# Bias copies made memory to memory, and a triangular inverse on 64x64 diagonal blocks, in a two-layer hybrid encoder

**Trace summary.** How to read it: one execution, slowest core, us unless ns; L and a number is a source line. 1 busy time by engine, 2 the same in 40 slices (tenths; PEclk the granted TensorE clock), 3 DMA queues, 4 the chain that set the end, 5 groups by cost and what they waited for, 6 DMA issues and landing times.

```text
span 1579.6 us, 23933 instructions
## 1 busy us (share of the span) xinstructions
PE 1492.6 (94%) x9958; PEld 1433.3 (91%) x9958; DVE 862.2 (55%) x1016; ACT 644.5 (41%) x763; POOL 149.3 (9%) x187
## 2 busy tenths in 40 slices
PE   6989999998799899999997999999898889999997
PEld 5989999997787799999997999999787769999997
DVE  4545544876564455554454554477754644555532
ACT  4423344664332453333442343366433244433433
POOL 2100001230010200000110000112201012000000
PEclk9999999999898799999998999999898889999999
DMA  6654355441011154444565444554300203454342
GB/s 202 185 181 141 112 150 178 146 122 44 27 57 35 60 161 151 141 126 139 179 170 154 134 133 128 165 159 146 97 1 29 80 18 108 159 160 139 115 145 61
DMA packets 229349, 191.24 MB, mean 121 GB/s; under 512 B 5053, under 2 KB 226654, under 8 KB 229142
## 3 DMA queue, kind: packets, MB, share of 16 engines
q1 hardware_dynamic: 225360, 181.94, 37.6%
q0 software_dynamic: 3472, 7.98, 2.4%
q10 hardware_dynamic: 438, 0.25, 0.1%
HBM read 184.56 MB, written 5.58 MB: 120 GB/s over the span
## 4 chain that ended last, share of the span: by engine, by line
PE 80%; DVE 10%; DMA 5%; ACT 3%; issue 2%; POOL 1%; ACTq 0%; DVEq 0%; POOLq 0%
PE psum L640 19%; PE psum L641 19%; PE psum L642 19%; PE psum L700 5%; PE psum L746 4%; PE psum L747 3%; PE psum L748 3%; DVE wlo L1231 3%; DMA raw<-in_w_ffn_gate 2%; DMA raw<-in_w_ffn_up 2%; PE psum L705 2%; DVE qkv L1356 1%; ACT whi L981 1%; POOL o_lo L591 1%; PE psum L789 1%
## 5 line engine op out<-in xcount | busy, mean ns | idle before, releaser
L981 ACT ACTIVATE whi<-raw 128x2048 fp32r<-128x2048 f32 (+1 forms) x192 | 333.4, 1737 | 587.1 <-PE psum L642 514.1
L1231 DVE TENSOR_TENSOR wlo<-raw,whi 128x2048 fp32r<-128x2048 f32 (+1 forms) x192 | 399.4, 2080 | 262.1 <-ACT whi L981 261.0
L640 PE MATMUL psum<-hh,whi 128*128 128x320 f32 x1408 | 438.9, 312 | 18.5 <-DVE wlo L1231 13.7
L641 PE MATMUL psum<-hl,whi 128*128 128x320 f32 x1408 | 437.4, 311 | 0.0
L642 PE MATMUL psum<-hh,wlo 128*128 128x320 f32 x1408 | 437.3, 311 | 0.0
L640 PEld LDWEIGHTS psum<-hh,whi 128*128 128x128 f32 x1408 | 266.6, 189 | 20.5 <-DVE wlo L1231 14.8
L641 PEld LDWEIGHTS psum<-hl,whi 128*128 128x128 f32 x1408 | 266.6, 189 | 0.1
L642 PEld LDWEIGHTS psum<-hh,wlo 128*128 128x128 f32 x1408 | 266.4, 189 | 0.0
L640 PE MATMUL psum<-act_hi,whi 128*128 128x320 f32 x704 | 217.9, 309 | 0.0
L641 PE MATMUL psum<-act_lo,whi 128*128 128x320 f32 x704 | 217.4, 309 | 0.0
L642 PE MATMUL psum<-act_hi,wlo 128*128 128x320 f32 x704 | 217.4, 309 | 0.0
(11 more groups left out here) (316 smaller groups left out, 1600.4 us busy)
## 6 DMA issues: line engine op xcount, KB each, us to landing
raw<-in_w_ffn_gate SPq DMA_DIRECT2D x44, 1024.0 KB, 5.4
raw<-in_w_ffn_up SPq DMA_DIRECT2D x44, 1024.0 KB, 5.4
raw<-in_w_ffn_down SPq DMA_DIRECT2D x64, 704.0 KB, 4.8
raw<-in_w_in SPq DMA_DIRECT2D x30, 1024.0 KB, 5.3
raw<-in_w_out SPq DMA_DIRECT2D x8, 1024.0 KB, 5.1
bias_copies<-bias POOLq DMA_DIRECT2D x2, 768.0 KB, 35.9
cst<-in_consts POOLq DMA_DIRECT2D x1, 1414.0 KB, 8.8
tok<-in_x_prompt SPq DMA_DIRECT2D x2, 512.0 KB, 5.1
```

The lines of the kernel that those rows point to most:

```text
L640: pe.matmul(out, wh, hi[:, k0 + k, :], start=start and k == 0, stop=False)
L641: pe.matmul(out, wh, lo[:, k0 + k, :], start=False, stop=False)
L981: ins = A(whi[:, u % SPLIT, 0:n], raw[:, u % RAW, 0:n], ACT.Copy)
L1231: V.tensor_tensor(wlo[:, s, 0:n], raw[:, u % RAW, 0:n], whi[:, s, 0:n].bitcast(F32), ALU.subtract).then_inc(lo_done, 1)
```

**Starting point.**

| | before |
|---|---|
| profiled execution, its time / its span | 1581.41 us / 1579.6 us |
| TensorE (PE) busy | 94% |
| VectorE (DVE) busy | 55% |
| ScalarE (ACT) busy | 41% |
| 270 to 590 us: PE busy, granted clock | 294.49 of 320 us, 0.93 |
| 1050 to 1370 us: PE busy, granted clock | 295.34 of 320 us, 0.91 |
| bias_copies<-bias, 768 KB, issue to landing | 35.9 us (median of 2) |
| masking one level (L1423), one correction (L1428) | 0.69 us each on DVE |
| 270 to 590 us, PE waits for DVE Vn L1431, ACT tmp L1135, DVE Us L1431 | 5.6, 2.9, 2.5 us |

**Task.**

```python
def gdn_chunk(S, q, k, v, g, beta):
    ...
    a_low = jnp.where(strict, jnp.einsum('bhik,bhjk->bhij', kb, k) * lmask, 0.0)
    m = a_low + jnp.eye(L, dtype=jnp.float32)
    rhs = jnp.concatenate([v * beta[..., None], kb * jnp.exp(decay)[..., None]], axis=-1)
    sol = lax.linalg.triangular_solve(m, rhs, left_side=True, lower=True, unit_diagonal=True)
    ...

def band_attn_prompt(q, k, v, rel_bias):
    ...
    s = s + rel_bias.astype(f32)[:, jnp.clip(rel, -REL_CLIP, REL_CLIP) + REL_CLIP]
    ...

def run(x, pos0, use_cache):
    for l in range(DEPTH):
        x = x + 0.5 * swiglu(rmsnorm(x, norm_ffn1[l]), w_ffn1_gate[l], w_ffn1_up[l], w_ffn1_down[l])
        m, st = token_mix(rmsnorm(x, norm_mix[l]), w_in[l], ...)
        x = x + m
        x = x + 0.5 * swiglu(rmsnorm(x, norm_ffn2[l]), w_ffn2_gate[l], w_ffn2_up[l], w_ffn2_down[l])
```

**Change tried.** The bias rows are first stored to a small array in device memory (6 KB), and the 128 copies are then made from there, device memory to device memory, with one contiguous row of 6 KB per copy. Before, they were read from four SBUF partitions.

The inverse is kept for the two 64x64 diagonal blocks of a tile side by side in one buffer (`both`: `Wt` its transpose, `Wn` itself), for the levels up to 32. Each product of a level is made per block on 64 partitions, the mask is applied by VectorE as it takes Y out of PSUM, and one subtraction corrects both halves. The last level (64) makes only the off-diagonal block, and ScalarE puts the blocks together in `Vt`. The constants hold 64-wide masks in place of 128-wide ones.

```diff
-    for s in (1, 2, 4, 8, 16, 32, 64):
-        j, q = i[:, None], i[None, :]
-        parts[f"level{s}"] = ((j // (2 * s) == q // (2 * s)) & (j // s % 2 == 0) & (q // s % 2 == 1)).astype(f)
+    j, q = i[:, None] % HB, i[None, 0:HB]
+    parts["block_ident"] = (j == q).astype(f)
+    parts["level1"] = ((j // 2 == q // 2) & (j % 2 == 0) & (q % 2 == 1)).astype(f)
+    for s in (2, 4, 8, 16, 32):
+        parts[f"below{s}"] = ((j // (2 * s) == q // (2 * s)) & (j // s % 2 == 1) & (q // s % 2 == 0)).astype(f)
...
+        bias_row = nc.dram_tensor("bias_row", (H, 384), F32, kind="Internal")
         bias_copies = nc.dram_tensor("bias_copies", (P, H, 384), F32, kind="Internal")
...
-        B.append(dict(U=square(B[1]["U"], 0, DEC), Us=square(B[1]["U"], half, DEC), Vn=square(B[1]["Us"], 0, DEC),
-                      Ysb=square(B[1]["Us"], half, DEC), lm=square(B[1]["lm"], 0, DEC),
-                      aT=square(B[1]["lm"], half, DEC), vb=B[1]["Vn"], kt=B[1]["Ysb"], Vt=square(rn[:, :, :], 0, DEC)))
+        B.append(dict(U=square(B[1]["U"], 0, DEC), Us=square(B[1]["U"], half, DEC), Vn=B[1]["Us"],
+                      Ysb=square(rn[:, :, :], 0, DEC), lm=square(B[1]["lm"], 0, DEC),
+                      aT=square(B[1]["lm"], half, DEC), vb=B[1]["Vn"], kt=B[1]["Ysb"], Vt=None))
+
+        def both(Vn, L):
+            v = Vn.rearrange("p h l -> p (h l)").rearrange("p (a h l) -> p a h l", a=2, h=H)
+            return v[0:L, 0], v[0:L, 1]
+
+        def halves(L):
+            return [slice(HB * c, HB * c + HB) for c in range(L // HB)]
+
         eD = square(tmp[:, 6:8, :])
 
         vn = B[0]["U"]
@@ -353,6 +360,7 @@
         state_loaded = sem("state_loaded")
         cache_loaded = sem("cache_loaded")
         row_loaded = sem("row_loaded")
+        row_stored = sem("row_stored")
         copies_stored = sem("copies_stored")
         bias_loaded = sem("bias_loaded")
         stored = sem("stored")
...
-                pool.dma_start(bias_copies.rearrange("p h x -> h p x"), row[:, None, :].to_broadcast([H, P, 384])
+                pool.dma_start(bias_row[:, :], row[:, :]).then_inc(row_stored, 16)
+                pool.wait_ge(row_stored, (layer + 1) * 16)
+                me.do(idle(5))
+                pool.dma_start(bias_copies.rearrange("p h x -> p (h x)"), bass.AP(bias_row, 0, [[0, P], [1, H * 384]])
                                ).then_inc(copies_stored, 16)
                 pool.wait_ge(copies_stored, (layer + 1) * 16)
                 me.do(idle(5))
...
-                            wait_drained(pool, ("Zt", 1, LEVELS[1][-1]))
+                            wait_drained(pool, ("Z", 1, LEVELS[1][-1]))
+                            pool.wait_ge(S["assembled"], 2)
+                        if t == 2:
+                            bi = square(bi, 0, DEC)
+                        else:
+                            me.do(pool.memset(B[t]["Vt"][HB:P, :, 0:HB], 0.0))
...
                         pe.wait_ge(S["tri_done"], t + 1)
                         for h in range(H):
-                            mm = turn(bank[0:L, h * L:(h + 1) * L], Vt[0:L, h, 0:L])
+                            for r in halves(L):
+                                mm = pe.matmul(bank[r, h * HB:(h + 1) * HB], Wt[r, h, :], C("block_ident")[r, :],
+                                               start=True, stop=True)
                         fill(mm, step)
                     elif kind == "Y":
                         s = step[2]
                         if s == LEVELS[t][0]:
                             wait_drained(pe, ("T1", t))
                         else:
-                            pe.wait_ge(S["level_done"], LEVEL_DONE[t, s // 2])
-                            wait_drained(pe, ("Zt", t, s // 2))
                             wait_drained(pe, ("Z", t, s // 2))
-                        heads(step, L, L, lambda h: Us[0:L, h, 0:L], lambda h: Vn[0:L, h, 0:L])
+                        for h in range(H):
+                            cols = slice(h * HB, (h + 1) * HB)
+                            if s == HB:
+                                mm = pe.matmul(bank[HB:P, cols], U[0:HB, h, HB:P], Wn[0:HB, h, :], start=True, stop=True)
+                                continue
+                            for r in halves(L):
+                                mm = pe.matmul(bank[r, cols], U[r, h, r], Wn[r, h, :], start=True, stop=True)
+                        fill(mm, step)
                     elif kind == "Z":
                         s = step[2]
                         wait_drained(pe, ("Y", t, s))
-                        open_bank(pe, ("Zt", t, s))
-                        heads(("Zt", t, s), L, L, lambda h: Ysb[0:L, h, 0:L], lambda h: Vt[0:L, h, 0:L])
+                        for h in range(H):
+                            cols = slice(h * HB, (h + 1) * HB)
+                            if s == HB:
+                                mm = pe.matmul(bank[0:HB, cols], Ysb[HB:P, h, 0:HB], Wt[HB:P, h, :], start=True, stop=True)
+                                continue
+                            for r in halves(L):
+                                mm = pe.matmul(bank[r, cols], Ysb[r, h, 0:HB], Wt[r, h, :], start=True, stop=True)
                         if s != LEVELS[t][-1]:
-                            open_bank(pe, step)
-                            heads(step, L, L, lambda h: Vt[0:L, h, 0:L], lambda h: Ysb[0:L, h, 0:L])
+                            for h in range(H):
+                                cols = slice((H + h) * HB, (H + h + 1) * HB)
+                                for r in halves(L):
+                                    mm = pe.matmul(bank[r, cols], Wt[r, h, :], Ysb[r, h, 0:HB], start=True, stop=True)
+                        fill(mm, step)
                     elif kind == "kS":
...
-                        wait_drained(pe, ("Zt", t, LEVELS[t][-1]))
+                        wait_drained(pe, ("Z", t, LEVELS[t][-1]))
+                        if t < 2:
+                            pe.wait_ge(S["assembled"], t + 1)
                         wait_drained(pe, ("kS", t) if t else ("vt", t))
-                        heads(step, L, P, lambda h: Vt[0:L, h, 0:L], lambda h: vb[0:L, h, :])
+                        solved = Wt if t == 2 else Vt
+                        heads(step, L, P, lambda h: solved[0:L, h, 0:L], lambda h: vb[0:L, h, :])
...
                         wait_filled(act, step)
-                        me.drain(A(Vn[0:L, :, 0:L], wide(small(step))[0:L], ACT.Copy), step)
-                    elif kind == "Y":
+                        me.drain(A(both(Vn, L)[1], small(step)[0:L, 0:H * HB].rearrange("p (h l) -> p h l", h=H),
+                                   ACT.Copy), step)
+                    elif kind == "Y" and step[2] == HB:
                         wait_filled(act, step)
-                        me.drain(A(Ysb[0:L, :, 0:L], wide(small(step))[0:L], ACT.Copy), step)
+                        me.drain(A(Ysb[HB:P, :, 0:HB], small(step)[HB:P, 0:H * HB].rearrange("p (h l) -> p h l", h=H),
+                                   ACT.Copy), step)
+                        Wt, _ = both(Vn, L)
+                        for n, r in enumerate(halves(L)):
+                            me.do(A(Vt[r, :, r], Wt[r, :, :], ACT.Copy), "assembled" if n else None)
...
-                        me.do(V.tensor_tensor(Vt[0:L, :, 0:L], U[0:L, :, 0:L], mask("level1"), ALU.mult))
-                        me.do(V.tensor_tensor(Vt[0:L, :, 0:L], mask("ident"), Vt[0:L, :, 0:L], ALU.subtract))
-                        me.do(V.tensor_tensor(Us[0:L, :, 0:L], U[0:L, :, 0:L], mask("level2"), ALU.mult), "tri_done")
+                        Wt, _ = both(Vn, L)
+                        for r in halves(L):
+                            me.do(V.scalar_tensor_tensor(Wt[r, :, :], U[r, :, r], -1.0, blocks("level1", r), ALU.mult, ALU.mult))
+                        me.do(V.tensor_tensor(Wt, Wt, blocks("block_ident", slice(0, L)), ALU.add), "tri_done")
+                    elif kind == "Y" and step[2] != HB:
+                        wait_filled(dve, step)
+                        me.drain(V.tensor_tensor(Ysb[0:L, :, 0:HB], bank[0:L, 0:H * HB].rearrange("p (h l) -> p h l", h=H),
+                                                 blocks(f"below{step[2]}", slice(0, L)), ALU.mult), step)
                     elif kind == "Z":
                         s = step[2]
-                        if s != LEVELS[t][-1]:
-                            wait_filled(dve, ("Y", t, s))
-                            me.do(V.tensor_tensor(Us[0:L, :, 0:L], U[0:L, :, 0:L], mask(f"level{2 * s}"), ALU.mult),
-                                  "level_done")
-                        wait_filled(dve, ("Zt", t, s))
-                        if s != LEVELS[t][-1]:
-                            wait_filled(dve, step)
-                        me.drain(V.tensor_tensor(Vt[0:L, :, 0:L], Vt[0:L, :, 0:L], wide(small(("Zt", t, s)))[0:L],
-                                                 ALU.subtract), ("Zt", t, s))
```

(36 more changed lines are left out.)

**After the run.** The edit saved 3.2% of the run time.

The changed kernel takes 1533.22 us (median of 4 runs, 1532.88 to 1533.79) against 1583.57 us before: a ratio of 0.968 with a 95% interval of 0.9666 to 0.9693, 50.4 us less. The forecast was 1546 us, so the direction and the range held, and the gain was a third larger than forecast.

The account below looks back on a forecast made before the run. TensorE, busy 94% of the span, was taken to bound the kernel. Copies 16 us, TensorE time of the inverse 18 us and shorter waits 4 us sum to 38 us, so 1546 us, range 1526 to 1568.

Parts of the forecast that it names:

- Bias copies, 16 us: At the two layer starts, faster copies stop delaying weight loads: 13 us of gaps plus 3 us of lower clock.
- the lower clock, put at 3 us: At the two layer starts, granted clock of 0.83 and 0.62 during the old copies; estimated worth 3 us.
- TensorE time of the inverse, 18 us: In the inverse, overlapping 64-wide products save 20 to 28 us over four tiles; three quarters passed on, 18 us.
- Shorter waits, 4 us: In the inverse chain, fewer VectorE passes and no ScalarE copy shorten waits by 4 us.
- the weight splits: In the inverse, Y now waits for VectorE behind weight splits of about 2 us.
- The other side: Slower, about 1625 us, if blocks do not overlap, VectorE adds 10 us a layer and weight loads stay late; chance 0.05.

Follow-up runs that it names:

- the products of each level half by half: Changed kernel with all upper-block products of the correction pair before all lower-block ones, and Y likewise ordered by block: 1554.01 us, ratio to before 0.9816.
- each product half by half: Changed kernel with each product reordered, all four heads of the upper block first, then all four of the lower: 1545.6 us, ratio to before 0.9777.

**Why the prediction was right in kind and too small.**

The larger part of the gain is the changed inverse, and its main cause is that the products of the two 64x64 blocks run beside each other on two quarters of TensorE's array; the other part is that the bias copies no longer hold up the weight loads. The measured parts: the inverse alone takes 30.3 us off (1552.07 against 1582.36 us), the copies alone 22.9 us (1559.46 us), both 50.4 us. Put the same small products in an order in which the two blocks of a level hardly run together, and 20.8 us come back (1554.01 against 1533.22 us), about as much as with the old copies put back (1552.07 us, 18.9 us more).

What then remains of the inverse, beside the copies alone, is 5.5 us (1559.46 to 1554.01 us), and that is a net. In the stretch of the inverse of the two large tiles, one in each layer, TensorE was idle 26.3 us with the copies alone and 19.0 us with the small products kept apart. Its work there also fell, from about 149 to 135 us if busy time at the lower of its two clock levels is counted as half (a rough estimate from the busy time at either level; the overlap takes it on to 117 us). But the granted clock went from 0.93 and 0.89 to 0.81 and 0.82, and the busy time as measured was 164.1 and 165.9 us. So the smaller products do save TensorE work, some 14 us by that estimate, but without the overlap the lower clock took it back. Why the clock was lower there is not shown.

The forecast of 38 us had three terms. Two were too small and one had the wrong sign, so that the sum came within 13 us is in part luck.

*Bias copies, 16 us, measured 22.9 us.* The mechanism was right: 13 us of gaps and some lower clock at the two starts of a layer, which the run with the copies alone shows as 7.5 and 10.6 us, 18.1 us. The mis-sized term is the lower clock, put at 3 us. Of the 18.1 us, about 14 us are gaps (5.7 and 8.1 us of idle TensorE before, none after) and about 4 us clock; a further 1.6 and 3.1 us came in the mixing stages, with TensorE's idle time there unchanged and its mean clock at 0.93 and 0.92 in place of 0.92 and 0.90. That makes about 9 us of clock. Why the clock differs that far behind the copies is not settled. Why they held up the loads is seen in the kernel before, by stretch (length, busy time by engine, granted clock, DMA share, GB/s):

```profile
70.00:86.00 16.00, 16.00 (x111) 16.00 (x110) 7.59 (x6) 3.02 (x3) 0.00 (x0) 1.00 0.25 30
834.00:846.00 12.00, 12.00 (x83) 12.00 (x83) 4.76 (x4) 2.65 (x2) 0.00 (x0) 1.00 0.25 29
```

A share of 0.25 is what four DMA engines of sixteen make, at 30 GB/s in all, while a weight load stays out for 32 and 34 us. The Trainium skill, DMA: Bandwidth & Descriptors, section "Why a DMA increments its semaphore by 16 and not by 1", says that a transfer uses the largest number of engines, up to 16, that divides the outermost dimension of both of its sides; the old transfer's is 4, and the 0.25 agrees. But with that outermost 4 kept and the source moved to device memory, the copies landed in 13.0 us in place of 35.9 us and the kernel took 1533.26 us. About four packets were in flight at a time in both, and a packet of 4.6 KB took 0.74 us out of SBUF and 0.18 us out of device memory. So the four engines alone were not the harm, but four engines bound for over 30 us by a slow source. Whether it is slow for its few partitions or for being SBUF as such was not tried.

*TensorE time of the inverse, 18 us, measured 30 to 34 us.* The forecast priced a group of products (four heads of both blocks) at 0.6 to 0.8 us, in place of 1.0 us, and let three quarters of 24 us through. Both steps were too cautious. A group takes 0.52 us where the next correction product follows, and 0.61 us for the first product of a level (Y); and nearly all of it came through: TensorE's busy time in the inverse stretches fell by 33.7 us with the inverse alone (167.08 to 133.36 us) and the stretches got 29.5 us shorter, and in the changed kernel the busy time fell by 29.6 us and the stretches got 26.7 us shorter. Priced at the upper clock, twenty levels of about 2.9 us (three groups of 0.98 us) that became 1.69 us make some 25 us. By the estimate above, all of TensorE's work there went from 149 to 117 us, 32 us less; the 7 us beyond the levels would be the turn and the last level of each tile, which got smaller too, but were not measured by themselves. The Trainium skill, TensorEngine Tiling (Array Packing), section "Key Properties", says that different tiles of the array load and multiply in parallel. The trace agrees: with the blocks in turn the records start in pairs, 7 ns apart, and the next pair 58 ns later, where half by half each record takes 55 ns; sixteen take 0.52 us in place of 0.89 us.

*Shorter waits, 4 us, measured as 3 to 4 us more.* This step failed. TensorE's idle time in the two inverse stretches went from 26.3 to 29.2 us (30.5 us with the inverse alone), though each level has fewer passes of VectorE and ScalarE. The fewer passes did shorten the chain: with the blocks' products kept apart, so that TensorE was busy about as long as before (165.9 against 167.1 us), it was idle only 19.0 us. The forecast left out that shorter products uncover what waits remain in that chain. The longest new wait, in the timeline of the changed kernel (idle time ahead of an instruction and its releaser in brackets):

```profile
389.04 0.45 ACT L1204 ACTIVATE prob<-prob,mx 64x192 f32<-64x192 f32 x1
...
389.68 0.18 DVE L1515 RECIPROCAL mx<-mx 128x3 f32<-128x3 f32 x1 [1.90 <-ACT prob L1204]
389.90 1.02 DVE L1517 TENSOR_SCALAR prob<-prob,mx 128x128 f32<-128x128 f32 x3
390.96 0.42 DVE L1461 TENSOR_TENSOR tmp<-psum,cst 128x256 f32<-128x256 f32 x1
391.42 0.42 DVE L1461 TENSOR_TENSOR Ysb<-psum,cst 128x256 f32<-128x256 f32 x1
391.53 0.76 PE L863 MATMUL psum<-Vn,tmp 64*64 64x64 f32 x9 [4.66 <-DVE tmp L1461]
```

The forecast saw that Y now waits for VectorE, but feared the weight splits. It is the softmax that stands ahead: VectorE waits 1.90 us for ScalarE's exponentials, divides for 1.02 us, and only then masks Y, while TensorE stands still for 4.66 us. Before, ScalarE took Y out, and the longest wait for it was 2.9 us. Here two sorts of work take turns on one engine, and the mask waits behind the softmax although it is itself shorter (0.42 us in place of 0.69 us).

The other side, a slower kernel by blocks that do not overlap, did not come about. With the overlap within the levels all but off, the kernel still took 1554.01 us, well under the one before.

**What to carry to other kernels.**

Where a small block-diagonal product is on TensorE's path, put the blocks on disjoint rows and columns and issue them in turn: with the products of each level half by half the kernel was 20.8 us slower. Look at DMA share and GB/s where a load lands late: 0.25 at 30 GB/s fitted a quarter of the engines tied up by another transfer, and making that transfer from device memory in place of four SBUF partitions gave 22.9 us. And when an engine takes over a PSUM exit, read what stands ahead of it in that engine's own order before counting on a shorter chain.

**What the runs showed that was not expected.**

Two blocks on different halves of the rows wrote to one PSUM bank, on different partitions, and still overlapped almost fully (a pair of records every 58 ns, where one alone takes 55 ns). The overlap also crosses step boundaries: with each product half by half, the next product's upper block ran beside the last one's lower block without being asked to, 1.47 us for the pair in place of 1.83 us.

The same 828 records of the inverse stretch in layer 0 cost 71.50 us at a mean granted clock of 0.82 and 66.19 us at 0.90, in two kernels that differ only in the bias copies some 290 us earlier. With the copies from device memory in the old order it was 81.9 us long, in place of 85.7 us, and the kernel took the same time. So this stretch can move by 4 to 5 us between variants without a change of its own, and a single stretch at one clock is no measure of a variant. What decides where the clock falls in it stays open.
